# Eight sums of a conditioning vector move from the first projection into the first attention

### What does this kernel compute?

```python
ada = jax.nn.silu(c) @ w_ada + b_ada
shift1, scale1, gate1, shift2, scale2, gate2 = jnp.split(ada, 6, axis=-1)

h = rms_norm(x, norm1_g) * (1 + scale1) + shift1
proj = h @ w_in                                     # first projection
...                                                 # conv branch, q, k, v, index scores
attn_out = dsa_attention(q, k, v, qi, ki, wi)       # first attention
mix = jnp.concatenate([conv_out, attn_out], axis=-1) @ w_out
x = x + gate1 * mix

h2 = rms_norm(x, norm2_g) * (1 + scale2) + shift2
x = x + gate2 * moe(h2, ...)
...                                                 # the second block
```

### What does the change do?

The sums number n = 0 to 23: 0 to 7 are `gate1`, 8 to 15 `shift2`, 16 to 23 `scale2`. After the change only 0 to 7 run in the first projection (steps 2 to 4). Sums 8 to 23 run in steps 18 to 33 of the first attention, one in every step, all from the one buffer `ada_l`; by their numbers those of `shift2` come first, in steps 18 to 25, and those of `scale2` in steps 26 to 33. Each load into `ada_l` waits until the sum before it has been done (`ada_used`), and the loads stand in SyncE's order behind the chunks 32 to 35 of the weight stream.

```diff
-            ADA_HOOK = [2, 2, 2, 3, 3, 3, 4, 4, 4, 5, 5, 6, 6, 7, 8, 9]
+            ADA_HOOK = [2, 2, 2, 3, 3, 3, 4, 4]
             ada_l = place("ada_l", [P, CW], 18944)
-            ADA_LATE = {18 + 2 * x: 16 + x for x in range(8)}
-            ADA_AFTER = {32: (16, 17), 33: (18,), 34: (19,), 35: (20, 21, 22, 23)}
+            ADA_LATE = {18 + x: 8 + x for x in range(16)}
+            ADA_AFTER = {32: (8, 9, 10, 11, 12), 33: (13, 14, 15, 16), 34: (17, 18, 19), 35: (20, 21, 22, 23)}
...
-                    for n in range(4, 16):
+                    for n in range(4, 8):
                         if ADA_HOOK[n - 4] + 5 == c:
                             sp.wait_ge(ada_used, 12 + n - 3)
                             sp.dma_start(ada_w[:, n % 4, :], wada[16 + n]).then_inc(ada_in[n % 4], 16)
                     for n in ADA_AFTER.get(c, ()):
                         sp.wait_ge(ada_used, 12 + n)
-                        if n == 16:
+                        if n == 8:
                             sp.wait_ge(sem("att_masked"), 17)
                         sp.dma_start(ada_l[:], wada[16 + n]).then_inc(ada_in[n % 4], 16)
...
-                ada(dve, ada_w[:, n % 4, :] if n < 16 else ada_l[:], 16 + n)
+                ada(dve, ada_w[:, n % 4, :] if n < 8 else ada_l[:], 16 + n)
...
-                for n in range(16):
+                for n in range(8):
                     if ADA_HOOK[n] == c:
                         ada_late(dve, n)
```

### Where does the old version spend its time?

One profiled execution on the slowest core, in us unless ns is written; L12 is line 12 of the kernel. 1 busy time (PEld: TensorE's weight loads), 2 busy tenths in 40 slices (PEclk: granted clock), 3 DMA queues, 4 the chain that ended last, 5 costly groups with the idle time before them and its releaser, 6 DMA issues.

```text
span 2431.2 us, 30820 instructions
## 1 busy us (share of the span) xinstructions
PE 2246.5 (92%) x10172; PEld 1759.6 (72%) x10172; DVE 1579.7 (65%) x2431; ACT 1194.2 (49%) x1766; POOL 240.5 (10%) x355
## 2 busy tenths in 40 slices
PE   6998999899999999982999899999899888999997
PEld 4776676778888888861766688888678556888885
DVE  7789766899999999977564733333552667333335
ACT  4433434588888888871335332333222674232332
POOL 0000000233333333320000000000020000000000
PEclk8999999999999999996999999999999899999998
DMA  8411244699999999977220133233222002322332
GB/s 321 174 62 61 87 158 157 241 353 396 384 391 397 394 387 382 380 264 313 70 70 10 61 104 98 97 98 104 87 87 95 27 18 70 104 95 95 103 101 82
DMA packets 97374, 424.04 MB, mean 174 GB/s; under 512 B 20305, under 2 KB 20561, under 8 KB 70496
## 3 DMA queue, kind: packets, MB, share of 16 engines
q1 hardware_dynamic: 77168, 386.86, 43.0%
q0 software_dynamic: 19648, 34.72, 3.8%
q10 hardware_dynamic: 432, 0.87, 0.1%
HBM read 421.81 MB, written 39.45 MB: 190 GB/s over the span
## 4 chain that ended last, share of the span: by engine, by line
PE 75%; DVE 11%; ACT 5%; issue 5%; DVEq 2%; DMA 2%; SPq 0%; POOLq 0%; POOL 0%; ACTq 0%
PE PS L297 22%; PE PS L299 21%; PE PS L298 21%; ACT wh L191 3%; PE PS L655 3%; PE PS L1914 2%; PE PS L677 2%; DVE wl L196 1%; PE PS L666 1%; DMA ada_wa<-wada 1%; DVEq L1224 1%; PE PS L1939 1%; DVE X L581 1%; DVE M L1221 1%; DMA YG<-expert_rows 1%
## 5 line engine op out<-in xcount | busy, mean ns | idle before, releaser
L196 DVE TENSOR_TENSOR wl<-raw,wh 128x1024 fp32r<-128x1024 f32 x239 | 292.5, 1225 | 385.2 <-ACT wh L191 378.6
L297 PE MATMUL PS<-HTh,wh 128*128 128x512 f32 x1248 | 503.0, 403 | 32.2 <-DVE HTl L607 19.4
L298 PE MATMUL PS<-HTl,wh 128*128 128x512 f32 x1248 | 490.7, 393 | 0.0
L299 PE MATMUL PS<-HTh,wl 128*128 128x512 f32 x1248 | 490.4, 393 | 0.0
L196 DVE TENSOR_TENSOR wl<-eraw,wh 128x1024 fp32r<-128x1024 f32 x384 | 458.7, 1222 | 16.3 <-ACT wh L191 12.6
L191 ACT ACTIVATE wh<-raw 128x1024 fp32r<-128x1024 f32 x239 | 251.9, 1056 | 383.0 <-PE PS L299 359.3
L191 ACT ACTIVATE wh<-eraw 128x1024 fp32r<-128x1024 f32 x384 | 392.5, 1054 | 14.6 <-PE PS L299 12.3
L297 PEld LDWEIGHTS PS<-HTh,wh 128*128 128x128 f32 x1248 | 237.1, 190 | 99.3 <-issue 37.1
L298 PEld LDWEIGHTS PS<-HTl,wh 128*128 128x128 f32 x1248 | 237.4, 190 | 50.7 <-issue 3.4
L299 PEld LDWEIGHTS PS<-HTh,wl 128*128 128x128 f32 x1248 | 237.0, 190 | 50.6
L297 PE MATMUL PS<-wh,XTh 128*128 128x512 f32 x536 | 222.7, 415 | 6.0 <-DVE wl L2103 2.8
(11 more groups left out here) (409 smaller groups left out, 3405.8 us busy)
## 6 DMA issues: line engine op xcount, KB each, us to landing
eraw<-wstream SPq DMA_DIRECT2D x192, 1024.0 KB
raw<-wstream SPq DMA_DIRECT2D x240, 512.0 KB, 3.3
YG<-expert_rows SPq DMA_DIRECT2D x16, 1024.0 KB, 15.2
ada_w<-wada SPq DMA_DIRECT2D x20, 512.0 KB, 5.3
eraw<-wexp SPq DMA_DIRECT2D x9, 1024.0 KB
ada_wb<-wada SPq DMA_DIRECT2D x2, 2048.0 KB, 15.7
ada_l<-wada SPq DMA_DIRECT2D x8, 512.0 KB, 3.4
ada_g<-wada SPq DMA_DIRECT2D x2, 2048.0 KB, 10.2
```

The lines of the kernel that those rows point to most:

```text
L196: nc.vector.tensor_tensor(wl[:, ci % RING, :], src, wh[:, ci % RING, :].bitcast(F32), ALU.subtract).then_inc(split_done, 1)
L297: nc.tensor.matmul(o, lh, rh, start=start, stop=False)
L298: nc.tensor.matmul(o, lh, rl, start=False, stop=False)
L299: return nc.tensor.matmul(o, ll, rh, start=False, stop=stop)
```

### How fast was the old version?

| | |
|---|---|
| time, median of 3 runs | 2425.0 us (2424.53 to 2428.9) |
| the profiled execution's own time | 2433.01 us |
| its span in the trace | 2431.2 us |
| TensorE (PE) busy | 2246.5 us (92%) |
| VectorE (DVE) busy | 1579.7 us (65%) |
| ScalarE (ACT) busy | 1194.2 us (49%) |
| DMA, mean over the span | 174 GB/s |
| loads into `ada_w` | 20 of 512 KB, median 5.3 us to landing |
| loads into `ada_l` | 8 of 512 KB, median 3.4 us to landing |

### What was expected?

It took TensorE to set the first projection's pace and the one buffer's round of load and sum to bound the attention's steps; 11 + 1 - 1 = 11 us slower gave 2436 us, range 2430 to 2442 us.

### Faster or slower?

The edit hardly moved the run time (+0.46%).

The change made the kernel slower: 2438.3 us median of 8 executions (2431.0 to 2441.1) against 2425.8 us before (2421.3 to 2430.5), a ratio of 1.0046 with a 95% interval of 1.0034 to 1.0058, so 8.2 to 14.1 us. The two profiled executions hide it: 2433.01 us before lies above all eight timed executions of that kernel, and 2432.53 us after near the lowest of its own. The traces are therefore compared by the stretch that the change touches, not by their spans (2431.2 and 2430.8 us).

The account below looks back on a forecast made before the run.

Parts of the forecast that it names:

- TensorE sets the pace in the first projection: First projection, 62 to 155 us: the eight sums leaving, some 10 us, came out of VectorE's idle time; little comes back.
- The 1 us expected back from the chain of index scores: First projection: ScalarE's relu and VectorE's additions, where TensorE's waits sum to 3.6 us; about 1 us gained.
- the price in the attention is not the eight sums but their one buffer: Attention: each load waits for the sum before, each sum for its load; one sum per step is slower than 4.07 us.
- a round takes about 4.85 us: Attention, one buffer: 1.23 us sum, about 0.1 us result read-out, 3.4 us load, about 0.1 us for two hand-overs.
- the 10.9 forecast: Attention: fourteen rounds of 4.85 us put step 32's sum at 336.8 us in place of 325.95, about 11 us later.
- VectorE waits for the load at the head of every step: Attention: this wait comes ahead of the masking and scaling TensorE needs, as a 4.85 us round exceeds the 4.07 us step.
- three loads stand behind a chunk of the weight stream: Attention: these loads may take up to 4.3 us to land, about 1 us more in all.
- behind the last scaling TensorE has only the last values to do before the output projection: Attention's end: only last values, then the output projection, follow the last scaling, so nearly all of the delay stays.
- the sum of 11 us: Whole kernel: 11 us of rounds plus 1 us of slower loads minus 1 us gained in the first projection.
- The other side: Pipeline slack hides the waits, index chain returns 3.6 us: about 2421.5 us. Chances: within 0.2% 0.12, faster by more 0.03.

Follow-up runs that it names:

- the pace alone changed: The kernel before, its eight attention sums moved to one per step in steps 26 to 33, same buffer and loads: 2433.4 us, ratio 1.0034.

### Why was the prediction right?

The main cause: the sixteen sums share one buffer, so that with one sum per step no step can be shorter than a round of sum and load. The steps took 4.64 us on average (64.97 us over 14 steps, none under 4.39), where the attention's steps had taken 4.07 us (57.01 over 14). A second buffer for the same sums and loads brings the kernel from 2438.3 back to 2427.6 us, within the uncertainty of the 2424.2 us measured for the kernel before, and the steps to 4.15 us.

- That TensorE sets the pace in the first projection, and the eight sums there ran in VectorE's idle time: right. TensorE was busy in 92.89 of the 93 us from 62 to 155 us in both kernels, VectorE's wait for the splits grew from 19.3 to 29.1 us, and the work removed is 9.8 us. The 1 us expected back from the chain of index scores did not come: TensorE's waits in it are 3.6 us in both traces.
- That the price in the attention is not the eight sums but their one buffer: right, and shown from three sides. The same work without loads took 2427.2 us; the same work with the same loads and two buffers 2427.6 us; the eight sums of the kernel before, merely moved to one per step in the attention's last steps, 2433.4 us.
- That a round takes about 4.85 us, made of 1.23 and 0.1 us of sum, 3.4 us of load and 0.1 us of hand-over: right in kind, 0.2 us too long on average. The load took 3.2 us in the median in this stretch, and where VectorE waited for it the sums stood 4.53 us apart. Over fourteen rounds that made 8.0 us in place of the 10.9 forecast.
- That VectorE waits for the load at the head of every step: only in ten of the sixteen. In five others its own work, the sum with it, took 4.84 us from sum to sum, more than the round; ahead of the first sum nothing had to be waited for.
- That three loads stand behind a chunk of the weight stream and may cost 1 us more: they did not. No load of the sixteen took over 3.5 us.
- That behind the last scaling TensorE has only the last values to do before the output projection: this missed a link. The last values need a bank of TensorE's accumulators that VectorE frees in step 33, one step behind the last scaling and behind that step's sum, and the sum waits for its load. From the last scaling to the output projection it took 5.34 us in place of 2.97. With a second buffer, so with the sum in its place but no wait for the load, it took 3.47 us: most of the 2.4 us is the load. With that sum put behind the attention it took 4.45 us, of which 1.48 us is TensorE at a lower clock.
- That the sum of 11 us came so close is in part luck, as its errors nearly cancel: 10.9, 1 and -1 us were forecast; the traces show 8.0 us of rounds and 2.4 us behind the last scaling, 10.3 us in all, and the times 12.5 us with an interval of 8.2 to 14.1.
- The other side, that slack hides the waits: VectorE's slack is real, as it took up 9.8 us of work for 1.5 us of time, but a step that can never be shorter than a round, with a round longer than the mean step, leaves nothing to catch up with. The Trainium skill's page "Trainium Kernel Development and Optimization" (Best Practices) advises two buffers so that transfers overlap computing; this case's runs agree, with 2427.6 us for two buffers against 2438.3 us for one. The Trainium skill's page "DMA: Bandwidth & Descriptors" (Anatomy of one DMA) says that DMA engines do not wait for semaphores: that wait is the issuing sequencer's, ahead of the transfer. The trace agrees: the load that begins at 337.28 us follows the sum that ends there, and none of its 3.24 us lies under the sum.

What stays open: the times moved by 12.5 us and the traces account for 10.3; the difference lies within the interval and was not traced. In the profiled executions the lag of 12.4 us dwindles later, in stages that the change does not touch: the experts' matmuls of line 1914 begin 10.0 us later (443.0 against 453.0 us) and end 8.7 us later (1042.9 against 1051.6), and at 1099.8 against 1104.7 us (line 2423) 4.9 us are left. From 1050 to 1090 us the granted clock was 0.96 before and 1.00 after. Whether the clock explains all of it was not followed up. The whole executions point the same way: at a mean granted clock of 0.969 they took 2423.6 to 2425.3 us before (four) and 2432.5 us after (one), at 0.967 2429.5 to 2432.7 us before (four) and 2438.4 us after (one), so 6 to 9 us more at equal clock, where the traces show 10.3. The median execution had 0.969 before and 0.966 to 0.967 after. How much of this lower clock the change brings, and how much is the draw of eight executions, is open; the two profiled executions had 0.967 before and 0.969 after, which fits that their spans hide the loss.

### What carries over to other kernels?

Compare the round of a buffer (use, hand-over, load) with the time between two uses, before comparing the work with the engine's idle time: here a 1.23 us instruction was nearly free in a step of 4.07 us, and its round of about 4.5 us was not. Such a round is a floor under each single step, so the slack of short steps is lost even where only some of them wait. Where uses come closer together than a round, add a buffer or keep the spacing. Then follow what stands behind the last use in program order: an instruction placed ahead of the one that frees a bank makes another engine wait for its load too.

### What did the runs show of the hardware?

TensorE's clock fell to its lower level (1.2 of 2.4 GHz) at the attention's end in each of the three kernels whose sums wait for the load, and in none of the three others, by one profiled execution of each (from 330 to 340 us 0.57, 0.69 and 0.54 against 1.00). The windows (columns as above) of the kernel after:

```profile
320.00:341.00 21.00, 15.36 (x69) 10.07 (x68) 14.05 (x36) 8.37 (x20) 0.00 (x0) 0.77 0.41 148
341.00:351.00 10.00, 9.27 (x45) 7.41 (x44) 3.23 (x8) 1.60 (x3) 0.00 (x0) 0.96 0.59 215
```

And of the kernel with the pace alone changed:

```profile
320.00:330.00 10.00, 7.39 (x42) 4.50 (x42) 7.48 (x20) 4.50 (x11) 0.00 (x0) 1.00 0.34 114
330.00:340.00 10.00, 6.40 (x32) 5.00 (x32) 4.64 (x11) 2.46 (x7) 0.00 (x0) 0.69 0.28 98
```

Before it fell, TensorE's weight loads had waited for VectorE's scaled probabilities, up to 3.4 us at once in the kernel after, 1.9 us with the pace alone changed and 3.3 us with the last sum behind the attention; in the three kernels that kept the clock the longest such wait was 0.8 to 1.1 us. That the waits are the cause is not shown: the same three executions had also been at 0.83 from 240 to 250 us, ahead of the attention's first sum, where the three others had 1.00. In the kernel after, the low stretch lies under the wait for the load, and the chain of waits shows no cost of it. It showed where the chain runs over TensorE: sixteen matmuls of values took 2.79 us in place of 1.77 once the last sum had been put behind the attention, and with the pace alone changed eight of them took 1.94 in place of 1.06.
